# A two-layer streaming encoder: program order of the input norm, the attention's finish, the norm tails and the first loads

## The diff under test

Most of it is the order of the list. In the attention's loop the finish of the last head (POST) moves between K and V; A0c moves ahead of G2c and G1b, A0b ahead of G2d, the output's second half (O, 1) ahead of ZV. In the last tile the pieces of layer 1 move behind the finish. The four loads of the output weights (WO1) move from steps 4, 6, 8, 9 of layer 1 to steps 8, 10, 11, 12, each with a wait of its own for that step's projection. The output projections (TL) skip the first block of a group, and their list is cut otherwise; TFb goes behind the second half of the next tile's TL; TRU moves to the fourth block of the next group, or towards the end. The first two input tiles are loaded ahead of the constants.

```diff
--- before.py
+++ after.py
@@ -146,36 +146,49 @@
     for n in range(NT):
         beside = []
         if 1 < n + 1 < NT:
-            beside.extend((k, n + 1, 0) for k in ("K", "V"))
+            beside.append(("K", n + 1, 0))
         if n > 0:
-            beside.extend([("POST", n - 1, 3), ("FIN", n - 1, 0)])
+            beside.append(("POST", n - 1, 3))
+        if 1 < n + 1 < NT:
+            beside.append(("V", n + 1, 0))
+        if n > 0:
+            beside.append(("FIN", n - 1, 0))
         if n + 1 < NT:
-            beside.extend((k, n + 1, 0) for k in (("G2", "Q") if n > 0 else ("G2",)))
+            beside.append(("G2", n + 1, 0))
+        if 1 < n + 1 < NT:
+            beside.append(("Q", n + 1, 0))
         if n > 0:
-            beside.extend([("FINb", n - 1, 0)])
+            beside.append(("FINb", n - 1, 0))
         if n + 1 < NT:
-            beside.extend([("G2b", n + 1, 0), ("G1", n + 1, 0)])
+            beside.append(("G2b", n + 1, 0))
+        if n + 1 < NT:
+            beside.append(("G1", n + 1, 0))
         if n + 2 < NT:
             beside.append(("A0", n + 2, 0))
         if n > 0:
             beside.append(("OT", n - 1, 0))
         if n + 1 < NT:
             beside.append(("G0", n + 1, 0))
-        beside.extend([("G4", n, 0), ("G4b", n, 0)])
+        beside.append(("G4", n, 0))
+        beside.append(("G4b", n, 0))
         if n > 0:
             beside.append(("O", n - 1, 0))
-        if n + 1 < NT:
-            beside.extend([("G2c", n + 1, 0), ("G1b", n + 1, 0)])
         if n + 2 < NT:
             beside.append(("A0c", n + 2, 0))
         if n + 1 < NT:
-            beside.extend([("G3", n + 1, 0), ("G2d", n + 1, 0)])
+            beside.append(("G2c", n + 1, 0))
+        if n + 1 < NT:
+            beside.append(("G1b", n + 1, 0))
+        if n + 1 < NT:
+            beside.append(("G3", n + 1, 0))
         if n + 2 < NT:
             beside.append(("A0b", n + 2, 0))
         if n + 1 < NT:
-            beside.append(("ZV", n + 1, 0))
+            beside.append(("G2d", n + 1, 0))
         if n > 0:
             beside.append(("O", n - 1, 1))
+        if n + 1 < NT:
+            beside.append(("ZV", n + 1, 0))
         if n + 3 < NT:
             beside.append(("X", n + 3, 0))
         if n == 0:
@@ -189,10 +202,9 @@
         if SAMPLE + 3 <= n < SAMPLE + 9:
             beside.append(("W1", n - SAMPLE - 3, 0))
         if n == NT - 1:
-            beside = [("PREP", 0, 0), ("N1L", 0, 0), ("N1L", 0, 1), ("POST", n - 1, 3), ("FIN", n - 1, 0), ("FINb", n - 1, 0)]
-            beside.extend([("CW", 0, 0), ("N1", 0, 0), ("N1L", 1, 0), ("N1", 0, 1), ("N1L", 1, 1), ("OT", n - 1, 0), ("G4", n, 0), ("G4b", n, 0)])
-            beside.extend([("NB", 0, 0), ("W1B", 0, 0), ("CW", 0, 1), ("N1", 1, 0), ("N1L", 1, 2), ("NB", 0, 1), ("O", n - 1, 0), ("CW", 0, 2), ("N1", 1, 1)])
-            beside.extend([("N1L", 1, 3), ("NB", 1, 0), ("O", n - 1, 1), ("CW", 0, 3), ("N1", 1, 2), ("NB", 1, 1), ("CW", 0, 4), ("N1", 1, 3), ("NB", 1, 2)])
+            beside = [("PREP", 0, 0), ("N1L", 0, 0), ("N1L", 0, 1), ("POST", n - 1, 3), ("FIN", n - 1, 0), ("CW", 0, 0), ("FINb", n - 1, 0), ("OT", n - 1, 0), ("G4", n, 0), ("G4b", n, 0)]
+            beside.extend([("N1", 0, 0), ("N1L", 1, 0), ("O", n - 1, 0), ("N1", 0, 1), ("N1L", 1, 1), ("NB", 0, 0), ("W1B", 0, 0), ("CW", 0, 1), ("O", n - 1, 1), ("N1", 1, 0), ("N1L", 1, 2), ("NB", 0, 1)])
+            beside.extend([("CW", 0, 2), ("N1", 1, 1), ("N1L", 1, 3), ("NB", 1, 0), ("CW", 0, 3), ("N1", 1, 2), ("NB", 1, 1), ("CW", 0, 4), ("N1", 1, 3), ("NB", 1, 2)])
             beside.extend([("CW", 0, 5), ("CW", 0, 6), ("CW", 0, 7), ("NB", 1, 3)])
         slots = spread(beside, n)
         nq = len(chunks(n))
@@ -211,15 +223,17 @@
     last = NT - 1
     out.extend([("POST", last, 3), ("FIN", last, 0)])
 
-    closing = {0: [("ONES", 0, 0)], 1: [("FINb", last, 0)], 3: [("OT", last, 0)], 4: [("O", last, 0), ("O", last, 1), ("WO1", 0, 0)], 6: [("PASS2", 0, 0), ("WO1", 1, 0)], 8: [("WO1", 2, 0)], 9: [("WO1", 3, 0)]}
+    closing = {0: [("ONES", 0, 0)], 1: [("FINb", last, 0)], 3: [("OT", last, 0)], 4: [("O", last, 0), ("O", last, 1)], 6: [("PASS2", 0, 0)]}
+    closing.update((s, [("WO1", k, s)]) for k, s in enumerate((8, 10, 11, 12)))
     late = {
         4: [("P2R", 0), ("P2A", 0), ("P2A", 1), ("P2C", 0)],
         5: [("P2A", 2), ("P2C", 1), ("P2B", 0), ("P2A", 3), ("P2C", 2), ("P2B", 1)],
         6: [("P2A", 4), ("P2C", 3), ("P2B", 2), ("P2A", 5), ("P2C", 4), ("P2B", 3)],
         7: [("P2A", 6), ("P2C", 5), ("P2B", 4), ("P2A", 7), ("P2C", 6), ("P2B", 5), ("XT", 0)],
-        8: [("P2C", 7), ("P2B", 6), ("P2B", 7), ("XT", 1), ("TL", (0, 0)), ("TL", (0, 1)), ("XT", 2)],
-        9: [("TL", (1, 0)), ("TL", (1, 1)), ("XT", 3), ("TL", (2, 0))],
-        10: [("TL", (2, 1)), ("TL", (3, 0)), ("TL", (3, 1))],
+        8: [("P2C", 7), ("P2B", 6), ("P2B", 7), ("XT", 1), ("TL", (0, 0)), ("XT", 2)],
+        9: [("TL", (0, 1)), ("TL", (1, 0)), ("XT", 3)],
+        10: [("TL", (1, 1)), ("TL", (2, 0)), ("TL", (2, 1))],
+        11: [("TL", (3, 0)), ("TL", (3, 1))],
     }
     steps = [(g, c) for g in range(NG) for c in range(8)]
 
@@ -229,9 +243,9 @@
         if tails:
             out.append(tails.pop(0))
             _, g, (i, j) = out[-1]
-            if j == 0 and scaled_later:
-                out.append(scaled_later.pop(0))
             if j == 1:
+                if scaled_later:
+                    out.append(scaled_later.pop(0))
                 out.append(("TF", g, i))
                 scaled_later.append(("TFb", g, i))
 
@@ -255,7 +269,7 @@
         out.extend([("PB", g, c), ("PA", g, c)])
         out.extend(closing.get(s, []))
         out.extend(norms[:half])
-        if c != 7:
+        if 0 < c < 7:
             tail(tails)
         out.append(("PG", g, c))
         if 0 < g < NG - 1:
@@ -275,19 +289,18 @@
                 out.append(("P2S", steps[s - 4][0], 0))
         while tails:
             tail(tails)
-        if c == 7 and ends_sequence(g) and g < NG - 1:
-            out.extend([("TRU", g, 0), ("TRU", g, 1)])
+        if c == 3 and g > 0 and ends_sequence(g - 1):
+            out.extend([("TRU", g - 1, 0), ("TRU", g - 1, 1)])
 
 
     e, p = NG - 1, NG - 2
-    out.extend([("CV", e, 5), ("ST", e, 4), ("P2C", p, 7), ("P2B", p, 6), ("P2B", p, 7), ("CV", e, 6), ("ST", e, 5), ("XT", p, 1), ("XT", p, 2), ("CV", e, 7), ("ST", e, 6)])
+    out.extend([("P2C", p, 7), ("P2B", p, 6), ("CV", e, 5), ("ST", e, 4), ("P2B", p, 7), ("CV", e, 6), ("ST", e, 5), ("XT", p, 1), ("XT", p, 2), ("CV", e, 7), ("ST", e, 6)])
     tails = [("TL", p, (i, j)) for i in range(len(tiles_of(p))) for j in range(2)]
     tail(tails)
-    out.extend([("ST", e, 7), ("P2S", e, 0)])
-    tail(tails)
-    out.extend([("TRU", e, 0), ("XT", p, 3), ("TRU", e, 1)])
+    out.extend([("ST", e, 7), ("P2S", e, 0), ("XT", p, 3)])
     tail(tails)
     out.append(("P2R", e, 0))
+    tail(tails)
     chain = []
     for x in range(10):
         chain.extend([(k, e, x - back) for k, back in (("P2A", 0), ("P2C", 1), ("P2B", 2)) if 0 <= x - back < 8])
@@ -299,7 +312,7 @@
             out.append(("XT", e, (m - 8) // 6))
     while tails:
         tail(tails)
-    out.extend([("XT", e, 2), ("XT", e, 3)])
+    out.extend([("TRU", e, 0), ("TRU", e, 1), ("XT", e, 2), scaled_later.pop(0), ("XT", e, 3)])
     tails = [("TL", e, (i, j)) for i in range(len(tiles_of(e))) for j in range(2)]
     while tails:
         tail(tails)
@@ -1363,6 +1376,7 @@
 
                 projections_done(at)
                 at.wait_ge(*complete("O", NT - 1, 1))
+                at.wait_ge(*complete("PB", x // 8, x % 8))
                 j, part = n // 2, slice(2 * (n % 2), 2 * (n % 2) + 2)
                 pool.dma_start(out=runs(wo1[:, j, :, :])[:, part, :], in_=wout1_d.ap()[j].rearrange("a p e -> p a e")[:, part, :]).then_inc(wo1_in[j], 16)
             elif kind == "ONES":
@@ -1388,13 +1402,13 @@
 
     def sync_program(sp):
         at = Seen(sp)
+        for n in range(2):
+            sp.dma_start(out=xg[:, n, :], in_=x_d.ap()[0, rows_of(n), :]).then_inc(x_in[n], 16)
         sp.dma_start(out=rbt[:, :], in_=rb_d.ap()).then_inc(rb_in, 16)
         sp.dma_start(out=rb15[:, :], in_=bass.AP(rb_d, 15 * 4, [[0, 32], [1, 4]])).then_inc(rb_in, 16)
         sp.dma_start(out=oh[:, :], in_=coh_d.ap()).then_inc(rb_in, 16)
         sp.dma_start(out=idf[:, :], in_=cid_d.ap()).then_inc(idf_in, 16)
         sp.dma_start(out=cols[:, :, :], in_=cols_d.ap()).then_inc(cols_in, 16)
-        for n in range(2):
-            sp.dma_start(out=xg[:, n, :], in_=x_d.ap()[0, rows_of(n), :]).then_inc(x_in[n], 16)
         sp.dma_start(out=wst[:, :, :], in_=ws_d.ap().rearrange("g i j -> i g j")).then_inc(ws_in, 16)
         sp.dma_start(out=maskp[:, :], in_=cmp_d.ap()).then_inc(masks_in, 16)
         sp.dma_start(out=masks[:, :], in_=cms_d.ap()).then_inc(masks_in, 16)
```

## The computation

```python
def layer0(x, cache_k, cache_v):                  # differential attention beside a gated MLP
    xn = rmsnorm(x, norm_g)
    q, k, v, g_a, u_b, v_b, g_b = split(xn @ w_in)     # 7 blocks of 512 columns
    s = q @ k.T / 8 + bias[bucket(k_pos - q_pos)]      # two maps per head, 4 heads
    s = where(k_pos // 64 <= q_pos // 64, s, -inf)
    p = softmax(s)
    o = (p[0] - lam * p[1]) @ v
    out_a = rmsnorm(o, subln_g) * 0.8 * silu(g_a)
    zv = layernorm(gelu(v_b)); zu = gelu(u_b)
    out_b = zu * spatial_gate(zv, w_s, b_s) * silu(g_b)   # causal, in chunks of 128 rows
    return x + concat(out_a, out_b) @ w_out, k, v, zv
def layer1(x, state):
    a, b, g = split(rmsnorm(x, norm_g) @ w_in1)        # 3 blocks of 1024 columns
    u = a * sigmoid(b)
    c = depthwise_conv31(concat(state, u)) + b_dw
    c = silu(layernorm(c)) * silu(g)
    return x + c @ w_out1, last 30 rows of u
y = rmsnorm(layer1(layer0(x)), final_g)
```

## Baseline

| | |
|---|---|
| median of 3 runs | 1844.19 us (1839.82 to 1844.44) |
| the profiled execution | 1842.2 us; span of its slowest core 1840.6 us |
| TensorE matmuls busy | 1549.8 us (84%) |
| VectorE, ScalarE, GpSimd busy | 896.5, 900.1, 578.3 us |
| TensorE busy, 150 to 1060 us (attention) | 794.5 us |
| TensorE busy, 1120 to 1180 us (layer 1 begins) | 32.5 us, granted clock 0.69 |
| TensorE busy, 1180 to 1790 us (layer 1) | 576.2 us, granted clock 0.98 |
| load of the second input tile, ahead of all weights | issued at 3.82 us, landed 6.82 us later |
| first projection's wait for weights | ends at 61.6 us |

### Profiler output for the unedited kernel

How to read it: one execution, slowest core, us unless ns; L and a number is a source line. 1 busy time by engine, 2 the same in 40 slices (tenths; PEclk the granted TensorE clock), 3 DMA queues, 4 the chain that set the end, 5 groups by cost and what they waited for, 6 DMA issues and landing times.

```text
span 1840.6 us, 39640 instructions; the slowest of 8 cores (1819.8 to 1840.6 us)
## 1 busy us (share of the span) xinstructions
PE 1549.8 (84%) x13476; PEld 908.8 (49%) x13476; DVE 896.5 (49%) x1808; ACT 900.1 (49%) x1852; POOL 578.3 (31%) x805
## 2 busy tenths in 40 slices
PE   2568888788999878899899774899999899999974
PEld 1344656465676545566566553344444444444431
DVE  1265565454544665564545440135464553636465
ACT  1235355556677445466577551335354353544442
POOL 2256454444434554454434460001001010011001
PEclk9789999899999989999999976899999999999998
DMA  7926113233221212212121145545545464554423
GB/s 151 164 58 95 59 52 91 53 81 76 53 70 36 70 35 70 70 36 70 36 70 36 62 94 84 122 118 145 145 130 159 135 153 137 142 161 129 135 80 126
DMA packets 129638, 174.27 MB, mean 95 GB/s; under 512 B 35106, under 2 KB 94806, under 8 KB 129442
## 3 DMA queue, kind: packets, MB, share of 16 engines
q1 hardware_dynamic: 106834, 132.74, 25.7%
q0 software_dynamic: 22608, 39.01, 11.2%
HBM read 133.77 MB, written 60.01 MB: 105 GB/s over the span
## 4 chain that ended last, share of the span: by engine, by line
PE 53%; DMA 11%; DVE 10%; issue 8%; POOL 8%; ACT 6%; SPq 2%; DVEq 1%; another core or an unknown queue 0%; ACTq 0%; POOLq 0%
PE pS L831 6%; PE pA L819 5%; PE pB L819 5%; PE pS L819 5%; PE pO L793 4%; PE pB L693 4%; PE pA L693 4%; PE pM L862 3%; DMA x_scr<-xg 3%; DMA w<-w_in 3%; DMA vo<-T 3%; PE pT L862 2%; PE pS L772 2%; PE pT_ L699 2%; PE pA L710 2%
## 5 line engine op out<-in xcount | busy, mean ns | idle before, releaser
L936 ACT ACTIVATE PT<-pS 128x512 bf16<-128x512 f32 (+2 forms) x390 | 213.9, 573 | 135.5 <-PE pS L772 134.8
L693 PE MATMUL pB<-w,xnT 128*128 128x512 bf16 x640 | 156.9, 389 | 10.6 <-DMA w<-w_in 8.7
L693 PE MATMUL pA<-w,xnT 128*128 128x512 bf16 x640 | 154.3, 385 | 10.7 <-DMA w<-w_in 8.5
L936 ACT ACTIVATE PT<-pM 128x512 bf16<-128x512 f32 (+1 forms) x194 | 111.5, 575 | 90.9 <-PE pM L772 90.8
L831 PE MATMUL pS<-U,cw 128*32 128x512 bf16 (+3 forms) x2560 | 128.9, 344 | 28.8 <-DMA U<-u_scr 22.9
L793 PE MATMUL pO<-VA,PT 128*128 128x130 bf16 x2176 | 146.7, 222 | 2.3 <-ACT PT L936 2.3
L772 PE MATMUL pS<-qT,KT 128*128 128x256 bf16 x726 | 133.6, 278 | 9.3 <-ACT PT L936 9.0
L1385 POOL TENSOR_SCALAR stt<-stt 128x1 f32<-128x1 f32 (+1 forms) x33 | 7.0, 214 | 425.4 <-ACT junk L1004 425.4
L699 PE MATMUL pT_<-idb,xs 128*128 128x128 bf16 x528 | 45.6, 237 | 111.8 <-DVE xs L1015 100.6
L793 PEld LDWEIGHTS pO<-VA,PT 128*128 128x128 bf16 x2176 | 135.8, 99 | 6.2 <-issue 2.7
L968 ACT ACTIVATE SG<-pS 128x512 bf16<-128x512 f32 (+2 forms) x72 | 39.4, 547 | 154.6 <-PE pS L819 147.2
(11 more groups left out here) (195 smaller groups left out, 3237.3 us busy)
## 6 DMA issues: line engine op xcount, KB each, us to landing
U<-u_scr SPq DMA_DIRECT2D x224, 135.0 KB, 3.2
x_scr<-xg SPq DMA_DIRECT2D x33, 512.0 KB, 2.8
x1n<-x_scr SPq DMA_DIRECT2D x33, 512.0 KB, 5.1
xg<-x SPq DMA_DIRECT2D x32, 512.0 KB, 3.9
xt<-x_scr POOLq DMA_DIRECT2D x32, 512.0 KB, 7.1
y<-xt SPq DMA_DIRECT2D x32, 512.0 KB, 3.1
ko<-T SPq DMA_DIRECT2D x32, 256.0 KB, 4.3
vo<-T SPq DMA_DIRECT2D x32, 256.0 KB, 4.3
```

The source lines that it names most:

```text
L693: mm = pe.matmul(bank[b][:, :], input_of(piece[1])[:, dt, :], w0[:, j, dt, :], start=dt == 0, stop=dt == 7)
L936: act.activation(out=PT[:, p % NPT, k, 0:e], in_=bank[b][:, 0:e], func=AF.Exp, scale=0.125).then_inc(out[b], 1)
```

## On the chip

Run time went down by 4.4%.

The changed kernel takes 1762.2 us (median) against 1842.01 us for the kernel before, run beside it: ratio 0.9555, 95% interval 0.9517 to 0.9594, 4.4% faster.

A forecast was written before the change was run, and what follows sets the result against it. The prediction took TensorE to set the pace where the change acts. Gains of 50 us (attention), 15 (layer 1's beginning), 10 (final projections) and 2 (first loads) summed to 77 us, giving 1767 us, range 1738 to 1800.

The forecast's parts named there:

- its largest term: Attention stage: a net gain of 50 us, mainly from moving the scaled input's piece A0c earlier in VectorE's order.
- The scaled input is late only through VectorE's order: Attention: A0c stands behind G2c and G1b; moving it ahead removes nearly all of TensorE's 71.8 us wait for xs.
- the risk: Attention loop: later G2d and ZV delay ScalarE, exponentials and stores; 1865 us if the 21.5 us wait doubled and the old returned.
- Half of the gain comes back as waits; attention nets 50 us: Attention: half the gain returns as waits in short tiles, on the GpSimd chain and stores, leaving 50 us.
- Half speed behind the pause costs some 10 us: Attention: eight output matmuls behind the xs wait take 3.41 us, not 1.74; eight such places are worth some 10 us.
- POST ahead of V gives 8 us: Attention, VectorE: FIN starts up to a microsecond sooner, worth perhaps 8 of the 15.1 us transposes wait for om.
- Layer 1's beginning gives 15 us: Layer 1's start: the identity's 7.1 us wait and most of the 14.4 us wait for U go, 15 us.
- its output projections 10 us: Layer 1: starting the final projections a step later takes perhaps 10 of 26.9 us of waiting.
- The inputs loaded first start the weights 2 us sooner: Kernel start: loading the inputs first starts the weights 2 us sooner, counted as a 2 us gain.
- The sum: Whole kernel: predicted gain of 50 + 15 + 10 + 2 = 77 us.

## Looking back

### Why the sum was right and the reasoning behind its largest term was not

**The cause.** VectorE runs its program in order, and before the change three things that TensorE needs in nearly every tile of the attention stood behind pieces of the gated MLP that wait for GpSimd: the scaled input xs behind G2c, the copy of the transposed input xnT behind G2d, and the second half of the output's sum behind ZV. The change puts all three ahead. Its largest part is these three moves together: with them alone the kernel took 1772.83 us, ratio 0.9623, of the whole change's 0.9555. In the mean of the eight cores they shortened the attention's loop from 905.5 to 836.9 us, 68.6 of the whole change's 74.3 us. In the six kernels of this table VectorE's order is all that differs from the kernel before; every other engine walks its pieces as before. The moves don't add up one by one:

| what is moved ahead of the MLP's pieces | ratio to the kernel before |
|---|---|
| xs | 1.000 |
| xnT | 1.0185 |
| xs and xnT | 1.0151 |
| the sum | 0.9896 |
| xs and the sum | 0.9766 |
| all three | 0.9623 |

Each kernel's trace shows the next gate. With xs alone ahead, the wait for xs fell from 76.5 to 18.3 us and K waited 40.4 us for xnT. With xnT ahead too, K's wait fell to 4.1 us, and V waited 69.1 us for the sum. With all three, the sum is waited for 1.0 us, xnT 6.4 us, and the largest wait left is 18.1 us, still for xs. The same waiting for GpSimd is still there: over the same 30 tiles VectorE is blocked in ZV for 69.9 us in the changed kernel, where it was 44.8 us before, but little that TensorE needs at once stands behind it any more.

VectorE's wait in ZV in the changed kernel, and in the kernel before (us in total, times, longest us):

```profile
DVE ZVB L1248 <- POOL T L1319: 69.9, 30, 2.3
```

```profile
DVE ZVB L1235 <- POOL T L1306: 44.8, 30, 1.8
```

By the Trainium skill, PSUM — Partial Sum Buffer, "Engine vs sequencer instructions", the queues of ScalarE, VectorE and GpSimd are strictly first in, first out; the trace agrees, with 2.92 us in which VectorE stood in ZV of the kernel with xs and xnT ahead, the sum that TensorE waited for right behind.

**The scaled input is late only through VectorE's order, and moving it takes nearly all of the wait away.** Right for the wait (76.5 to 18.3 us with this move alone), wrong for the time: the move alone gave ratio 1.000 (0.999 to 1.001). The step that failed is taking a wait's length for its worth without asking what stands next in the same engine's order. The prediction didn't name the moves of the copy and of the sum as parts of the gain. It named the pieces that they pass, G2d and ZV, as the risk: these would hold up ScalarE, the exponentials and the stores. That didn't come: in the loop TensorE waits 12.8 us for the exponentials, before 20.9 us, and ScalarE 22.2 us for V's store, before 25.0 us. With xs and xnT moved and the sum left behind ZV the kernel did take 1867.23 us, near the 1865 us given for the risk, but through the wait for the sum; that the two numbers are close is chance.

**Half of the gain comes back as waits; attention nets 50 us.** Mis-sized: the loop gave 77.1 us on core 3 (910.6 to 833.5 us), and 74.3 us in the mean of the eight cores. On core 3 idle time fell by 51.2 us. The wait for xs fell by 59.1 us, to 17.4 us. What came back were 12.4 us of the values' product waiting for POST and 6.8 us for xnT, well under half.

**Half speed behind the pause costs some 10 us, by eight places in a chain of 160 us.** Right in kind, too small: that chain shows four slowed groups of output matmuls, of 2.77 to 3.41 us, and the loop has 30 tiles. Equal matmuls took 25.9 us less in the loop, 16.8 of it in the output matmuls behind the old pause, at a granted clock of 0.99 instead of 0.96.

**POST ahead of V gives 8 us.** About right. The times don't show it: with POST put back the kernel took 1762.28 us, and the changed kernel 1762.2 us in other runs, with ratios of 0.959 and 0.9555 whose intervals overlap. The loops do, in the mean of eight cores of one execution each: 837.4 us with POST put back against 831.2 us, and 836.9 us with the three moves alone against 830.7 us with the three moves and POST. With POST ahead of V and the three moves taken back it was 891.3 us, against 905.5 us before. So POST is worth 6 us beside the three moves and 14 us without them. The wait for om, from which the prediction took its 8 us, is less than half of it: on core 3 it was 9.7 us with POST put back and 7.0 us in the changed kernel.

**Layer 1's beginning gives 15 us, as the output weights no longer load there, its output projections 10 us.** Mis-sized both ways. The first group took 24.9 us less: the 7.1 us wait for the identity is gone, and the waits for U fell from 22.9 to 10.0 us there. The second took 17.3 us more, which leaves 7.6 us. The second group is where the moved weight loads and the moved transposes of the kept rows now stand; TensorE is idle there for 11.9 us instead of 0.3 us, 7.0 us of it in the wait of these transposes for cst, and its granted clock is 0.91 instead of 1.00. Which of the two moves does it was not tried. The rest of layer 1 took 13.0 us less; the wait for yb fell from 26.9 to 4.4 us, and that for cst rose from 4.8 to 13.8 us. With the loop's new order alone the kernel took 1764.78 us, ratio 0.9599 (0.9577 to 0.9621), so that layer 1, last tile and first loads together are some 8 us, with intervals that overlap.

**The inputs loaded first start the weights 2 us sooner.** Right for the start, nothing for the time. On core 3 the second input tile's load was issued at 1.52 instead of 3.82 us, and the first weights' at 9.24 instead of 11.27 us. The first projection still began at 31.7 us, before at 31.0 us (the 61.6 us in the table of the kernel before end the wait of a later projection). No gain can be seen: VectorE's copy of K for the third tile came at 110.0 us before and 111.5 us after (means of the eight cores, which lie up to 19 us apart).

**The sum** of 77 us met 79.8 us by luck in its parts: on core 3 the attention's surplus (77 for 50) made up for the missing gains elsewhere (12 for 27).

### What to carry to other kernels

When an engine waits for pieces that a second engine runs in order, list every result that the first one needs per round, and for each what stands ahead of it on the second engine and what that waits for. Move them all ahead of the pieces that wait for a third engine, and don't judge the moves one by one: here xs and xnT together made the kernel 1.5% slower, xs and the sum 2.3% faster, and all three 3.8% faster. A blocked engine is harmless as long as nothing urgent stands behind the block.

### What was new of the hardware

Scaling 128x1024 elements from f32 to bf16 on VectorE took 747 ns in the kernel before (745 to 749 ns over the loop), and 1386 ns in the median after the change (1341 to 1405 ns). The place in the order decides: over the loop the median was 747 ns in the two experiments that left the scaling where it was (xnT alone ahead, the sum alone ahead), and 1382 to 1385 ns in the four that moved it (xs alone, xs and xnT, xs and the sum, all three). At the new place it runs beside GpSimd's square of the gelu values. In the first two tiles of the changed kernel, at 19.3 and 23.6 us, where GpSimd runs nothing beside it, the same instruction takes 0.75 us. The rows of the changed kernel (over the loop: ns, least, median, most; then one tile of the loop, start us and us, first GpSimd, then VectorE; last over the whole kernel, where the least is that of the first tiles):

```profile
L1028 DVE TENSOR_SCALAR xs<-xg,stt x30: 1341/1386/1405, 134.7 to 936.8; 128x1024 bf16<-128x1024 f32 x30
```

```profile
641.58 1.04 POOL L1305 TENSOR_TENSOR T<-T 128x512 f32<-128x512 f32 x1
```

```profile
641.83 1.34 DVE L1028 TENSOR_SCALAR xs<-xg,stt 128x1024 bf16<-128x1024 f32 x1
```

```profile
L1028 DVE TENSOR_SCALAR xs<-xg,stt x33: 746/1351/1405, 19.3 to 936.8; 128x1024 bf16<-128x1024 f32 x33
```

VectorE's instruction starts 0.25 us after GpSimd's and takes 0.59 us more than alone, where 0.79 us of GpSimd's were still to run. Seen from the other side, GpSimd's power on 128x4 elements had a median of 1352 ns before, when the scaling ran beside it, and 1037 ns after; it was 1352 ns in the two experiments that left the scaling in its place, and 1037 or 1038 ns in the four that moved it. By the Trainium skill, SBUF — State Buffer, "Who interferes with whom", a tensor_scalar in a mode with two ports and a GpSimd instruction take a shared pair of ports in turn, and the second one to issue is blocked until the first is through. The rows agree in direction, and roughly in size, with 0.59 us more where 0.79 us were still to run; that GpSimd is the cause rests on these overlaps, as no run took its instruction away. The 0.6 us in each tile lie where TensorE still waits 17.4 us for xs in 14 places; how much of that wait they make was not tried.
